# Key and receptance projections of a delta-rule block multiplied as high and low parts

### What is the reference?

```python
x_prev = jnp.pad(xn, ((0, 0), (1, 0), (0, 0)))[:, :-1]
xmix = xn[None] + (x_prev - xn)[None] * mu[:, None, None, :]
rkvg = jnp.einsum('cbsd,cde->cbse', xmix[:4], w_in)
r, k, v, g = rkvg[0], rkvg[1], rkvg[2], rkvg[3]
xw, xa = xmix[4], xmix[5]
w_pre = (w0 + jnp.tanh(xw @ w1) @ w2).astype(f32)
decay = jnp.exp(-jnp.exp(-jax.nn.softplus(-w_pre) - 0.5))
a = jax.nn.sigmoid((a0 + (xa @ a1) @ a2).astype(f32))
...
kk = k * k_k.astype(f32).reshape(H, N)
kk = kk / jnp.maximum(jnp.linalg.norm(kk, axis=-1, keepdims=True), 1e-12)
k = k * (1.0 + (a - 1.0) * k_a.astype(f32).reshape(H, N))
...
state = (state * w_t[:, :, None, :]
         - s_kk[..., None] * (kk_t * a_t)[:, :, None, :]
         + v_t[..., None] * k_t[:, :, None, :])
```

### Which lines change?

The four key and receptance tiles leave the plain set. ScalarE makes high parts of their sixteen pieces, in places of their own, and of the two mixtures; GpSimd makes the low parts of the pieces, VectorE those of the mixtures. GpSimd makes the first four pieces' low parts ahead of the mixtures and the other twelve once the key mixture is split. The small projections of w and a move behind the first two pieces of the second key tile. The value mixture moves behind both decay additions and waits for the second piece of the second receptance tile. Twenty dummy matmuls stand ahead of the first key tile. Pp moves to another place in SBUF, the key norm's first half waits for both key halves, and GpSimd's first product for the receptance tiles.

```diff
-PLAIN = {W_PLE0, W_PLE1} | set(range(W_RKVG, W_RKVG + 7))
+PLAIN = {W_PLE0, W_PLE1} | set(range(W_RKVG + 4, W_RKVG + 7))
...
         def high(m, *dims):
+            if m in KR_HIGH:
+                return shaped(KR_HIGH[m], dims)
             return shaped(high_r[:, PIECE * (m % RING):PIECE * (m % RING + 1)], dims)
...
+        KR_HIGH = {4 * W_RKVG + i: place_r(f"kr_high{i}", at * S + PIECE * (i % 2), PIECE)
+                   for i, at in enumerate((10, 10, 11, 11, 6, 6, 1, 1, 4, 4, 5, 5, 13, 13, 6, 6))}
+        KH, KL, RH, RL = (shaped(place_r(name, at * S, S), (KT, SEQ)) for name, at in
+                          (("key_high", 0), ("key_low", 13), ("rec_high", 2), ("rec_low", 12)))
+        SPLIT_MIX = {"k": (KH, KL), "r": (RH, RL)}
...
-        Pd, Pi, Pp, aN, rN = (view(i * S, NT, D) for i in (4, 5, 6, 7, 8))
+        Pd, Pi, Pp, aN, rN = (view(i * S, NT, D) for i in (4, 5, 11, 7, 8))
...
             load_row(5)
+            low_until(4 * W_RKVG + 4)
 
             pool.wait_ge(hg_ready, 4)
             load_row(6)
+            pool.wait_ge(mix_ready, 4)
+            low_until(4 * W_RKVG + 16)
...
                 pool.wait_ge(kk_unit, j + 1)
+                used(pool, W_RKVG + 3)
                 nc.gpsimd.tensor_tensor(bet[:, :, hl], kap[:, :, hl], aN[:, :, hl], ALU.mult).then_inc(pool_step, 1)
...
             mlp_act(act, 1, split_until)
+            split_until(4 * W_RKVG + 4)
...
+            def mixture_high(name, n, b):
+
+                u = slice(2 * b, 2 * b + 2)
+                act.wait_ge(mix_made, 4 * n + b + 1)
+                nc.scalar.copy(SPLIT_MIX[name][0][:, u, :], mixture[name][:, u, :]).then_inc(mix_high, 1)
+
+            for b in range(4):
+                mixture_high("k", 0, b)
+            split_until(4 * W_RKVG + 8)
             projected(0, kN)
             act.wait_ge(lora_filled, 1)
             nc.scalar.activation(lt[0:64, 0, :], psum[0:64, 4, 0:SEQ], ACT.Tanh).then_inc(lora_out, 1)
             act.wait_ge(lora_filled, 2)
             nc.scalar.copy(lt[0:64, 1, :], psum[0:64, 5, 0:SEQ]).then_inc(lora_out, 1)
+            for b in range(4):
+                mixture_high("r", 1, b)
+                split_until(4 * W_RKVG + 8 + b + 1)
             projected(1, kN)
+            split_until(4 * W_RKVG + 16)
...
-                    used(dve, W_RKVG + 1)
+                    used_piece(dve, 4 * (W_RKVG + 3) + 1)
...
                         bank_out(dve, 4 * T_N5 + b)
                         settle(nc.vector.tensor_tensor(dT[:, k:k + 2, :], xTs[:, k:k + 2, 0:SEQ], xTs[:, k:k + 2, 1:SEQ + 1],
                                                        ALU.subtract))
+                        if b:
+                            mixture_low("k", 0, b - 1)
                     ins = nc.vector.scalar_tensor_tensor(out=mixture[name][:, k, :], in0=dT[:, k, :],
                                                          scalar=c8(f"mu{MU[name]}")[:, k:k + 1],
                                                          in1=xTs[:, k, 1:SEQ + 1], op0=ALU.mult, op1=ALU.add)
                     if k % 2 == 1:
-                        ins.then_inc(mix_ready, 1)
+                        ins.then_inc(mix_made if name in SPLIT_MIX else mix_ready, 1)
+
+            def mixture_low(name, n, b):
+
+                u = slice(2 * b, 2 * b + 2)
+                dve.wait_ge(mix_high, 4 * n + b + 1)
+                nc.vector.tensor_tensor(SPLIT_MIX[name][1][:, u, :], mixture[name][:, u, :], read(SPLIT_MIX[name][0][:, u, :]),
+                                        ALU.subtract).then_inc(mix_ready, 1)
 
             mix(0)
+            mixture_low("k", 0, 3)
             mix(1)
             mix(2)
             for t in range(NT):
                 ins = nc.vector.tensor_scalar(h[:, t, :], hg[:, t, :], r4[:, t:t + 1], None, ALU.mult)
             ins.then_inc(h_ready, 1)
             mix(3)
+            for b in range(4):
+                mixture_low("r", 1, b)
             mix(4)
             four_banks = psum[:, 4:8, :].rearrange("p (t q) n -> p t (q n)", t=NT)
             for i, (dst, name) in enumerate(((sg, "w0"), (aN, "a0"))):
                 r_ = row_of(name)
                 dve.wait_ge(lora2_filled, i + 1)
                 nc.vector.tensor_tensor(dst, four_banks, r_.unsqueeze(1).broadcast_to([P, NT, D]), ALU.add).then_inc(lora2_read, 1)
-                if i == 0:
-                    mix(5)
+
+            mix(5)
...
-                dve.wait_ge(proj_act, j + 1)
+                dve.wait_ge(proj_act, 2)
...
-                pe_piece(pe, W_RKVG + c, i, 2 * (c % 2), mixture[name])
+                pe_piece(pe, W_RKVG + c, i, 2 * (c % 2), SPLIT_MIX[name] if name in SPLIT_MIX else mixture[name])
...
+            hold_clock(0, 20)
             project("k", 0)
+            project_piece("k", 1, 0)
+            project_piece("k", 1, 1)
             pe.wait_ge(lor_landed, 32)
             evacuated(pe, T_N5)
             for i, name in enumerate(("w", "a")):
@@ -2085,7 +2127,8 @@
                     ins = nc.tensor.matmul(psum[0:64, 4 + i, 0:SEQ], lora1_sb[:, i, k, :], mixture[name][:, k, :],
                                            start=(k == 0), stop=(k == KT - 1))
                 ins.then_inc(lora_filled, 1)
-            project("k", 1)
+            project_piece("k", 1, 2)
+            project_piece("k", 1, 3)
             pe.wait_ge(lora_out, 2)
             decay_banks(0)
             project("r", 2)
```

More of the change, by code:

```diff
@@ L524, in build @@
         MU = {"r": 0, "k": 1, "v": 2, "g": 3, "w": 4, "a": 5}
+        mix_made, mix_high = sem("mix_made"), sem("mix_high")
         mixture = {"k": xm[0], "w": view(4 * S, KT, SEQ), "a": view(5 * S, KT, SEQ), "v": xm[0], "r": xm[1], "g": xg}
```

### What does the profiler show before the change?

One profiled execution on the slowest core, in us unless ns is written; L12 is line 12 of the kernel. 1 busy time (PEld: TensorE's weight loads), 2 busy tenths in 40 slices (PEclk: granted clock), 3 DMA queues, 4 the chain that ended last, 5 costly groups with the idle time before them and its releaser, 6 DMA issues.

```text
span 1119.6 us, 20408 instructions
## 1 busy us (share of the span) xinstructions
PE 1065.5 (95%) x8618; PEld 884.6 (79%) x8618; DVE 511.9 (46%) x677; ACT 548.3 (49%) x873; POOL 725.6 (65%) x454
## 2 busy tenths in 40 slices
PE   9999999999999889999998999899999988999897
PEld 8788888999889779999886445599976776777675
DVE  2125276231238958235447348455475342223533
ACT  7437365444457756455432123221325457368834
POOL 6976459998857699988870006320146756996863
PEclk9999999999999899999999999999999999999999
DMA  9561445555546445555565343200014544543241
GB/s 367 211 232 61 134 164 174 189 188 188 188 151 201 157 150 176 189 187 187 190 207 167 114 141 136 97 4 4 4 43 148 187 148 148 170 153 129 97 140 58
DMA packets 45866, 167.32 MB, mean 149 GB/s; under 512 B 5616, under 2 KB 5872, under 8 KB 45456
## 3 DMA queue, kind: packets, MB, share of 16 engines
q1 hardware_dynamic: 43328, 156.97, 41.9%
q0 software_dynamic: 2448, 9.05, 2.5%
HBM read 164.95 MB, written 1.05 MB: 148 GB/s over the span
## 4 chain that ended last, share of the span: by engine, by line
PE 78%; DVE 10%; ACT 7%; POOL 3%; issue 2%; DVEq 0%; ACTq 0%
PE psum L434 26%; PE psum L471 17%; PE psum L685 15%; PE psum L2187 5%; PE psum L446 3%; POOL ring_r L771 2%; PE psum L244 1%; PE psum L2336 1%; PE psum L207 1%; ACT high_r L935 1%; PE psum L1958 1%; DVE arena L1712 1%; PE psum L2254 1%; PE psum L2414 1%; PE psum L2075 1%
## 5 line engine op out<-in xcount | busy, mean ns | idle before, releaser
L771 POOL TENSOR_TENSOR ring_r<-ring,high_r 128x512 fp32r<-128x512 f32 (+1 forms) x374 | 646.9, 1759 | 164.8 <-ACT high_r L935 153.8
L935 ACT CAST high_r<-ring 128x1024 fp32r<-128x1024 f32 x249 | 256.7, 1050 | 199.2 <-DMA ring<-w 198.3
L471 PE MATMUL psum<-x_high,high_r 128*128 128x256 f32 x640 | 182.4, 285 | 2.8 <-DVE x_low L308 2.8
L471 PE MATMUL psum<-x_low,high_r 128*128 128x256 f32 x640 | 181.1, 283 | 0.0
L471 PE MATMUL psum<-x_high,ring_r 128*128 128x256 f32 x640 | 181.0, 283 | 0.0
L657 DVE TENSOR_TENSOR arena<-arena 128x512 f32<-128x512 f32 x32 | 55.5, 1733 | 170.4 <-ACT arena L633 170.3
L471 PEld LDWEIGHTS psum<-x_high,high_r 128*128 128x128 f32 x640 | 122.7, 192 | 4.1 <-issue 3.5
L471 PEld LDWEIGHTS psum<-x_low,high_r 128*128 128x128 f32 x640 | 122.7, 192 | 0.5
L471 PEld LDWEIGHTS psum<-x_high,ring_r 128*128 128x128 f32 x640 | 122.7, 192 | 0.0
L434 PE MATMUL psum<-high_r,x_high 128*128 128x512 f32 x256 | 102.3, 400 | 1.7 <-DVE x_low L304 1.6
L434 PE MATMUL psum<-ring,arena 128*128 128x512 f32 x224 | 101.2, 605 | 2.1 <-DVE arena L1563 2.1
(11 more groups left out here) (347 smaller groups left out, 1856.3 us busy)
## 6 DMA issues: line engine op xcount, KB each, us to landing
ring<-w SPq DMA_DIRECT2D x288, 512.0 KB, 3.4
row<-rows POOLq DMA_DIRECT2D x14, 512.0 KB, 5.6
arena<-relt SPq DMA_DIRECT2D x2, 1536.0 KB, 11.0
h<-x SPq DMA_DIRECT2D x1, 1024.0 KB, 5.0
arena<-lora POOLq DMA_DIRECT2D x2, 512.0 KB, 9.1
out<-h SPq DMA_DIRECT2D x2, 512.0 KB, 2.6
con<-consts SPq DMA_DIRECT2D x1, 529.0 KB, 4.7
arena<-pT POOLq DMA_DIRECT2D x2, 256.0 KB, 3.5
```

What stands on the lines that cost most here:

```text
L471: ins = nc.tensor.matmul(out, a, b, start=(k == 0 and q == 0), stop=(k == KT - 1 and q == 2))
L771: ins = nc.gpsimd.tensor_tensor(low(m)[:, part], raw(m)[:, part], read(high(m))[:, part], ALU.subtract)
L935: nc.scalar.copy(high(m), raw(m)).then_inc(high_made, 1)
```

### How fast was the old version?

| | us |
|---|---|
| median of 3 runs | 1121.9 (1119.6 to 1123.69) |
| profiled execution, its time | 1121.5 |
| profiled execution, span | 1119.6 |
| PE busy | 1065.5 (95%) |
| POOL busy | 725.6 (65%) |
| ACT busy | 548.3 (49%) |
| DVE busy | 511.9 (46%) |

### Faster or slower?

New time over old: 1.0062, so slower.

The changed kernel is slower: 1130.13 us in the median of 7 runs (1125.73 to 1131.35) against 1123.04 of the kernel before. The ratio is 1.0062, with a 95% interval of 1.0044 to 1.008. The profiled execution has a span of 1127.4 us against 1119.6.

The account below looks back on a forecast made before the run. TensorE was taken to set the pace around the change, but most of its 13 us saving to become a wait. A subtraction 4 us earlier, against stretched mixtures, left 2 us gained: 1120 us, 8 in 10 between 1113 and 1127.

Parts of the forecast that it names:

- the start: First key piece on TensorE: starts about 2.5 us later, for the low parts of the key mixture.
- TensorE's gain does not reach the end: Sixteen split pieces save about 13 us on TensorE; most becomes a wait ahead of the transposes behind the value tile.
- The subtraction: VectorE's subtraction, needing the running sums and first half of key norm: about 670 us instead of 674.01, 4 us earlier.
- middle case: Between the 4 us earlier subtraction and a gain lost to mixtures stretched beside GpSimd's low parts: 2 us gained.
- TensorE's way to the value mixture: TensorE's walk to the second receptance tile's second piece: 14 split pieces at 2.7 us, reached at about 660 us.
- The value mixture ahead of the key norm: On VectorE the 3.25 us value mixture precedes 7 us of key norm; both bring the subtraction to about 670 us.
- the strongest case against: Stretched mixtures make receptance low parts and decay sums 8 us late, idle TensorE's clock falls: near 1127 us; slower given 0.32.

### Why was the prediction wrong?

**Main cause.** The projection stage, counted from VectorE's last instruction of the norm ahead of it, starts about 5 us late, and nothing behind it makes that good. The new casts of the first key tile stand in ScalarE's queue ahead of the squares of that norm, and ScalarE waits 7.17 us there for a weight piece that has not landed. The squares begin at 595.02 instead of 589.68 us, the stage at 607.12 instead of 602.38. Of these 4.74 us about 3.8 are the wait, and 0.9 come from two tiny sums of the norm beside GpSimd's new low parts (1.27 us instead of 0.35). With only this wait, the casts and as many GpSimd subtractions put into the kernel before, it took 1127.88 us against 1122.46, where the whole change took 1130.13 against 1123.04. With the two late casts moved between the squares, the changed kernel took 1127.27 us.

The Trainium skill, PSUM — Partial Sum Buffer, section "Engine vs sequencer instructions", calls the queues of ScalarE, VectorE and GpSimd strict FIFO (first in, first out). The trace agrees: VectorE had written the squares' input by 589.9 us, and they began only behind the last cast, at 595.02.

**The step that failed: the start.** The prediction let the first key piece start about 2.5 us later, for the low parts of the key mixture alone. That term was right: from the stage's start to TensorE's first key piece it took 3.26 us before and 5.57 after. What was left out, and so put at nothing, is that the work ahead of the stage is moved by 4.74 us. The line that casts the first four pieces stood in the diff, ahead of the squares; no term was made for its wait.

**TensorE's gain does not reach the end: right.** The prediction saved 13 us on sixteen pieces and said that most would turn into a wait ahead of the transposes behind the value tile. A split piece took 2.74 us (mean of the first five, 612.69 to 626.38 us) to 2.84 instead of 3.48, which is 10 to 12 us for sixteen; TensorE waited 7.89 us ahead of the transposes for GpSimd's last product. From the stage's start to the end of that product it took 102.81 us after and 103.04 before.

**The subtraction: too early.** VectorE's subtraction in the running sums of the decay, on which GpSimd's last products hang, was forecast 4 us earlier, and a middle case took 2 us off for stretched mixtures. Counted from the stage's start it came 0.20 us earlier (71.43 for 71.63). GpSimd's low parts did stretch the mixtures, 14.67 us for w and a where 6.43 are needed alone. This costs 2.5 us at the subtraction: with the low parts cut to 16 columns of 1024 it came 68.95 us behind the start. That is a little more than the middle case took. Even then it is 2.7 us ahead of the kernel before and not 4, so TensorE's way to the value mixture was reckoned about 1.3 us too short: its fourteen split pieces took 39.0 us there, 2.79 each with the steps between them, where 2.7 were reckoned. The Trainium skill, GPSIMD Engine Reference, section "Key points", has GpSimd contend with VectorE instructions that have two SBUF inputs; the mixtures, with two such inputs, agree, at 0.92 us each for 0.40.

**The value mixture ahead of the key norm: right in place, dearer to move than it looks.** Moved behind the subtraction, it frees 4.85 us there, but it then stands ahead of the second half of the key norm, which GpSimd's later products wait for and which now runs beside GpSimd's first product. So 3.05 of the 4.85 us are lost again by GpSimd's last product, and the kernel still took 1129.93 us.

**The clock: named only in the strongest case against.** That case let the receptance low parts and the decay sums come 8 us late and the clock fall in the idle time, and ended near 1127 us. Counted from the stage's start the subtraction was not late at all, but TensorE's wait ahead of the transposes does go with a lower granted clock. From the waits of the changed kernel (engine, what waited, for what: us, times, longest), and then from its windows (length, busy us and instructions of PE, PEld, DVE, ACT and POOL, PEclk, DMA share, GB/s):

```profile
PE psum L252 <- POOL arena L830: 7.9, 1, 7.9
```

```profile
690.00:700.00 10.00, 10.00 (x36) 5.46 (x36) 9.97 (x6) 0.19 (x1) 7.71 (x3) 1.00 0.37 114
700.00:710.00 10.00, 2.14 (x5) 0.59 (x5) 8.94 (x4) 0.99 (x1) 9.84 (x5) 0.82 0.28 96
710.00:720.00 10.00, 9.73 (x42) 6.49 (x43) 2.61 (x4) 2.36 (x5) 0.47 (x1) 0.84 0.30 105
```

From the end of GpSimd's last product to the start of the chunked core it took 20.61 us instead of 19.59, so 1.0 us. In the kernel before with the late start alone TensorE did not wait there, the clock stayed at 1.00, and it took 19.59. TensorE had stood idle from 702.1 us on in the changed kernel. With the two late casts moved, the wait was as long (7.9 us, from 699.3 us on), the clock in four windows of 5 us from 700 to 720 us was 0.73, 0.50, 0.75 and 1.00 (1.00, 0.63, 0.69 and 1.00 in the changed kernel; 1.00 is 2.4 GHz, 0.50 is 1.2), and the same stretch took 21.68 us, 2.1 more than before.

With the late casts moved, the low parts cut and the value mixture moved, all at once, the kernel took 1120.91 us against 1122.46, no measurable difference. In its profile the stretch from the stage's start to the end of GpSimd's last product fell from 103.04 to 97.69 us, yet the median keeps little of that, for a reason that stays open.

### What carries over to other kernels?

Work made ahead for the next stage stands in a queue with the end of the present one: look at which transfer it waits for, and put it where the engine would idle with the piece already landed. When TensorE and a chain through the other engines end at the same wait, as at 705.5 us in the kernel before, a faster TensorE gains nothing until that chain is shortened as well. Count stretches from a common start in both traces: two stages of equal length, one late, look like a slow stage.

### What was not expected of the hardware?

- VectorE's tiny sums of one column suffer beside GpSimd too: two took 1.27 us beside its subtractions in the changed kernel, 1.58 with the two late casts moved, and 0.35 without.
- GpSimd itself loses far less than VectorE: its 512-column subtraction took 1.44 us beside the w and a mixtures (11.55 us for eight) and 1.26 alone (5.04 for four), while those mixtures took more than twice as long.
- A wait of TensorE for 7.89 us, with a clock of 0.82 and 0.84 in the two windows of 10 us around it, cost only 1.0 us behind it. A wait of the same length cost 2.1 us with the two late casts moved, where the clock fell to 0.50 in the 5 us from 705 to 710 us.
